# Half of the silu gate and of the convolution projected behind the first mix instead of ahead of it

### Which function is being tuned?

```python
h = x * (1.0 + scale1) + shift1
cb, cc, ch, q, k, v, r, glr = jnp.split(h @ w_in, offs, axis=-1)     # conv: 3 x 512 columns; r: 512
y_conv = cb * causal_depthwise_conv3(cc * ch, conv_w)
o = gla_chunked(q, k, v, log_a)                                      # 4 heads, chunks of 64
y_gla = rms_normalised(o) * gla_norm_g * silu(r)
y = concat(y_conv, y_gla) @ w_out
x1 = layernorm(alpha * x + (1.0 + gate1) * y)
h2 = x1 * (1.0 + scale2) + shift2
s = (h2 @ wq) . subkeys          # 8 heads, 2 x 128 scores; top 16 of each, top 16 of their 256 sums
out = layernorm(alpha * x1 + (1.0 + gate2) * sum_k softmax(top)_k * gelu(u[idx_k] . h2) * v[idx_k])
```

### What does the change do?

The tiles of the silu gate (10, 11) and of the first two convolution products (2, 4) now also give half jobs: tokens 0 to 255 ahead of the first mix, tokens 256 to 511 behind it. Since the ring has been filled anew by then, four tiles (10, 11, 2, 4) are loaded a second time. The three taps of the convolution become a function of their own; the gate of heads for tokens 256 to 511 is applied later (`gate_dense_half`). On VectorE, group 0 and half of group 1 now stand ahead of `add_x(2)`.

```diff
+        again = [10, 11, 2, 4]
+        again_slot = [1, 2, 3, 1]
...
-            elif n < len(tiles) - 4:
...
+            elif t in (q_tile, k_tile):
+                jobs += [(n, "q" if t == q_tile else "k", i, i, 0, SEQ) for i in range(2)]
             else:
-                kind = ("cb", "cc", "ch")[t // 2]
-                jobs += [(n, kind, 2 * (t % 2) + i, i, 0, HALF_SEQ) for i in range(2)]
-                later += [(n, kind, 2 * (t % 2) + i, i, HALF_SEQ, SEQ) for i in range(2)]
+                kind, first = kind_of(t)
+                jobs += [(n, kind, first + i, i, 0, HALF_SEQ) for i in range(2)]
+        for t in (3, 5, 1, 10, 11, 2, 4, 0):
+            n = len(tiles) + again.index(t) if t in again else tiles.index(t)
+            kind, first = kind_of(t)
+            later += [(n, kind, first + i, i, HALF_SEQ, SEQ) for i in range(2)]
...
-            sp.wait_ge(s_job, n_first + 6)
+            def load_win_again(i):
+
+                sp.wait_ge(s_job, n_first + (2, 4, 6, 8)[i])
+                col = WT * again[i]
+                sp.dma_start(w_ring[:, again_slot[i], :, :],
+                             w_in[:, col:col + WT].rearrange("(k p) c -> p k c", p=P)).then_inc(s_w[again_slot[i]], 16)
+
+            for i in range(4):
+                load_win_again(i)
+            sp.wait_ge(s_job, n_first + 10)
             sp.dma_start(wq[1], wq_tiles[1]).then_inc(s_wq[1], 16)
...
+            def gate_dense_half():
+                for hd in range(GH):
+                    dve.wait_ge(s_ja, read_by[n_first + 6 + hd][1])
+                    gate_output(hd, HALF_SEQ, SEQ).then_inc(s_mixd, 1)
...
             add_x(0)
             front(0)
-            conv_job(n_first)
-            conv_job(n_first + 1)
+            conv_job(n_first + 2)
+            conv_job(n_first + 3)
+            taps(2, HALF_SEQ, SEQ)
+            taps(3, HALF_SEQ, SEQ)
             first_select(0)
+            add_x(1)
+            front(1)
             conv_job(n_first + 4)
             conv_job(n_first + 5)
-            for s in range(3):
-                dot(0, s)
-            add_x(1)
-            front(1)
-            conv_job(n_first + 6)
-            conv_job(n_first + 7)
-            for s in range(3, 9):
+            for s in range(6):
                 dot(0, s)
             first_select(1)
+            for s in range(6, 11):
+                dot(0, s)
+            conv_job(n_first + 12)
+            conv_job(n_first + 13)
+            taps(0, HALF_SEQ, SEQ)
+            taps(1, HALF_SEQ, SEQ)
+            gate_dense_half()
+            dve.drain()
+            conv_job(n_first + 14)
+            conv_job(n_first + 15)
+            for s in range(11, TOPK):
+                dot(0, s)
+            group(1, 0, 8)
             add_x(2)
             front(2)
-            for s in range(9, 12):
-                dot(0, s)
+            group(1, 8, 11)
             add_x(3)
             front(3)
-            for s in range(12, TOPK):
-                dot(0, s)
-            for n in range(1, NF + LAG):
+            group(1, 11)
+            for n in range(2, NF + LAG):
                 group(n)
...
             project(n_first)
             project(n_first + 1)
             turn(0)
-            pe.wait_ge(s_lnz, 1)
             project(n_first + 2)
             first_query(0)
             project(n_first + 3)
             first_scores(0)
+            mix(1)
             project(n_first + 4)
             project(n_first + 5)
-            mix(1)
+            turn(1)
             project(n_first + 6)
+            first_query(1)
             project(n_first + 7)
-            front(1)
-            mix(2)
-            mix(3)
+            first_scores(1)
+            for j in range(8, 14):
+                project(n_first + j)
             pe.wait_ge(s_wq[1], 16)
             pe.wait_ge(s_qe, 2)
             half_query(1, 0, pc)
-            turn(2)
+            project(n_first + 14)
             pe.wait_ge(s_scr, 1)
+            pe.wait_ge(s_qe, 3)
             half_scores(1, bank[6], qT0[:, :, 0:DT]).then_inc(s_sc, 1)
+            project(n_first + 15)
+            mix(2)
+            mix(3)
+            turn(2)
             turn(3)
```

More of the change, by code:

```diff
@@ L121, in build @@
         gate_up = temps[0:RANK, 1792:2048]
-        cgate = h2f[:, :, :].rearrange("p h (c t) -> p c h t", c=CC)
         uconv = yf[:, :, :].rearrange("p h d -> p (h d)").rearrange("p (c t) -> p c t", c=CC)
@@ L126, in split @@
             return ap.rearrange("p (h t) -> p h t", h=2)
-        def cgate_of(i, lo, hi):
-            return cgate[:, i] if hi - lo == SEQ else cgate[:, i, lo // (SEQ // 2), :]
         q_ = mid[:, 0:1024].rearrange("p (c t) -> p c t", c=GP)
@@ L255, in build @@
         s_mix = sem("mix_ready")
+        s_mixd = sem("mix_of_dense_half_ready")
         s_wg = sem("w_out_rows_gated")
@@ L342, in build, with kind_of @@
         jobs, later = [], []
+        again = [10, 11, 2, 4]
+        again_slot = [1, 2, 3, 1]
+        def kind_of(t):
+            if t >= r_tile:
+                return "r", 2 * (t - r_tile)
+            return ("cb", "cc", "ch")[t // 2], 2 * (t % 2)
         for n, t in enumerate(tiles):
@@ L347, in build @@
                 jobs += [(n, "v", (t - v_tile, i), i, 0, SEQ) for i in range(2)]
-            elif n < len(tiles) - 4:
-                kind, first = {q_tile: ("q", 0), k_tile: ("k", 0), r_tile: ("r", 0), r_tile + 1: ("r", 2)}.get(
-                    t, (("cb", "cc", "ch")[t // 2 % 3], 2 * (t % 2)))
-                jobs += [(n, kind, first + i, i, 0, SEQ) for i in range(2)]
-            else:
-                kind = ("cb", "cc", "ch")[t // 2]
-                jobs += [(n, kind, 2 * (t % 2) + i, i, 0, HALF_SEQ) for i in range(2)]
-                later += [(n, kind, 2 * (t % 2) + i, i, HALF_SEQ, SEQ) for i in range(2)]
+            elif t in (q_tile, k_tile):
+                jobs += [(n, "q" if t == q_tile else "k", i, i, 0, SEQ) for i in range(2)]
+            else:
+                kind, first = kind_of(t)
[4 more added lines that the diff above has]
+            later += [(n, kind, first + i, i, HALF_SEQ, SEQ) for i in range(2)]
         n_first = len(jobs)
@@ L363, in build, with w_load @@
             read_by.append((e, counts[e]))
-        n_attn = sum(job[1] not in ("cb", "cc", "ch") for job in jobs)
-        job_bank = [j % 4 if j < n_attn else (j - n_attn) % 2 if j < n_first else (j - n_first) % (4 if j < n_first + 6 else 2)
+        n_attn = sum(job[1] not in ("cb", "cc", "ch") for job in jobs[:n_first])
+        job_bank = [j % 4 if j < n_attn else (j - n_attn) % 2 if j < n_first else (j - n_first) % 2
                     for j in range(len(jobs))]
         before = [max((m for m in range(j) if job_bank[m] == job_bank[j]), default=None) for j in range(len(jobs))]
-        first_job = [min(j for j, job in enumerate(jobs) if job[0] == n) for n in range(len(tiles))]
-        last_job = [max(j for j, job in enumerate(jobs) if job[0] == n) for n in range(len(tiles))]
+        n_loads = len(tiles) + len(again)
+        first_job = [min(j for j, job in enumerate(jobs) if job[0] == n) for n in range(n_loads)]
+        last_job = [max(j for j, job in enumerate(jobs) if job[0] == n) for n in range(n_loads)]
         def w_slot(n):
-            return (n - len(tiles)) % 4
+            return (n - len(tiles)) % 4 if n < len(tiles) else again_slot[n - len(tiles)]
+        def w_load(n):
+            return sum(w_slot(m) == w_slot(n) for m in range(n + 1))
         MT = 3 * KC
@@ L530, in gather_v @@
                     pool.wait_ge(s_vu, row - RV + 1)
+                    pool.nop(nofuse=True)
+                elif row == 0:
+                    pool.wait_ge(s_mixd, GH)
                     pool.nop(nofuse=True)
@@ L648, in copy_job @@
                 elif kind == "r":
-                    nc.scalar.activation(r_[:, i, :], src, ACT.Silu).then_inc(s_ja, 1)
+                    nc.scalar.activation(r_[:, i, lo:hi], src[:, 0:hi - lo], ACT.Silu).then_inc(s_ja, 1)
                 else:
-                    copy(cgate_of(i, lo, hi), split(src) if hi - lo == SEQ else src[:, 0:hi - lo]).then_inc(s_ja, 1)
+                    copy(uconv[:, i, lo:hi], src[:, 0:hi - lo]).then_inc(s_ja, 1)
             def square(hd):
@@ L664, in _ @@
                     gate_logs()
-                if j == n_attn - 3:
+                if j == n_attn - 5:
                     gate_exps()
@@ L677, in _ @@
             copy_job(conv + 6)
+            root(1)
             copy_job(conv + 7)
-            root(1)
             square(2)
@@ L749, in half_query @@
                 copy(dst, ps[:, :].rearrange("p (a t) -> p a t", a=2)[:, :, 0:DT]).then_inc(s_qe, 1)
+            copy_job(n_first)
             ln_root(1)
+            copy_job(n_first + 1)
             turned(0)
-            copy_job(n_first + 2)
             first_query(0)
-            copy_job(n_first + 3)
             exp_gathered(0)
@@ L758, in _ @@
             turned(1)
+            copy_job(n_first + 6)
```

(71 more changed lines are left out.)

### What does the profiler show before the change?

How to read it: one execution, slowest core, us unless ns; L and a number is a source line. 1 busy time by engine, 2 the same in 40 slices (tenths; PEclk the granted TensorE clock), 3 DMA queues, 4 the chain that set the end, 5 groups by cost and what they waited for, 6 DMA issues and landing times.

```text
span 1567.9 us, 16266 instructions
## 1 busy us (share of the span) xinstructions
PE 1388.3 (89%) x5099; PEld 911.5 (58%) x5099; DVE 1188.2 (76%) x2476; ACT 280.6 (18%) x618; POOL 685.3 (44%) x578
## 2 busy tenths in 40 slices
PE   2999999989999999999999867799999789999700
PEld 2474677555478888888888756644444334444300
DVE  4640364766899999999998799996776767676688
ACT  2313001012112121212121278800000000000001
POOL 1003200235865454545556610056556565666570
PEclk9999999999999999999999999999999989999955
DMA  9954111458999999999999920089999999999982
GB/s 341 409 191 162 54 41 42 160 205 304 320 322 403 375 382 372 375 376 387 403 407 399 409 100 1 1 319 409 409 409 409 408 409 401 409 402 409 347 303 112
DMA packets 138923, 474.12 MB, mean 302 GB/s; under 512 B 15019, under 2 KB 30933, under 8 KB 134741
## 3 DMA queue, kind: packets, MB, share of 16 engines
q0 software_dynamic: 75648, 274.24, 45.8%
q1 hardware_dynamic: 59334, 194.65, 32.2%
q10 hardware_dynamic: 3856, 4.19, 0.8%
HBM read 464.64 MB, written 8.39 MB: 302 GB/s over the span
## 4 chain that ended last, share of the span: by engine, by line
PE 52%; DMA 19%; DVE 17%; issue 5%; POOL 4%; DVEq 1%; ACT 1%; POOLq 0%; ACTq 0%
DMA rings<-in_peer_v,idx 18%; PE pc L1537 7%; PE pd L1537 7%; PE pa L1537 7%; PE pb L1537 7%; PE pa L1272 7%; DVE yf L1100 5%; DVE temps L1126 4%; POOL rings L501 4%; PE pb L1396 3%; PE pc L1457 3%; PE pa L1457 3%; DVE big L1137 2%; PE pb L1272 2%; DVE big L829 1%
## 5 line engine op out<-in xcount | busy, mean ns | idle before, releaser
L501 POOL DMA_INDIRECT rings<-in_peer_v,idx x256 | 306.0, 1195 | 468.3 <-DVE yf L1100 428.6
L501 POOL DMA_INDIRECT rings<-in_peer_u,idx x256 | 308.5, 1205 | 243.2 <-DVE idx L1011 103.2
L1100 DVE SCALAR_TENSOR_TENSOR yf<-rings,temps,yf 128x1024 f32<-128x1024 f32 x254 | 327.0, 1288 | 85.5 <-DMA rings<-in_peer_v,idx 82.9
L1076 DVE CUSTOM_DVE_ANT_0 rings<-rings,h2f 128x1024 f32<-128x1024 f32 x256 | 317.0, 1242 | 85.7 <-DMA rings<-in_peer_u,idx 83.6
L1565 PE MATMUL pa<-rings,big 128*128 128x512 f32 x256 | 122.3, 600 | 13.8 <-DMA rings<-in_peer_v 13.1
L1565 PE MATMUL pb<-rings,big 128*128 128x512 f32 x256 | 121.2, 596 | 0.0
L1565 PE MATMUL pb<-hT,big 128*128 128x512 f32 x256 | 120.3, 592 | 0.0
L1565 PE MATMUL pa<-hT,big 128*128 128x512 f32 x256 | 120.3, 592 | 0.0
L1272 PE MATMUL pa<-hT,big 128*128 128x256 f32 (+2 forms) x368 | 118.8, 481 | 0.0
L1537 PE MATMUL pc<-hT,rings 128*128 128x256 f32 x512 | 113.1, 379 | 0.0
L1537 PE MATMUL pd<-hT 128*128 128x256 f32 x512 | 113.1, 379 | 0.0
(11 more groups left out here) (227 smaller groups left out, 1630.5 us busy)
## 6 DMA issues: line engine op xcount, KB each, us to landing
rings<-in_peer_ut SPq DMA_DIRECT2D x64, 512.0 KB, 6.8
hT<-in_peer_ut SPq DMA_DIRECT2D x64, 512.0 KB, 6.9
rings<-in_peer_v SPq DMA_DIRECT2D x64, 512.0 KB, 6.8
hT<-in_peer_v SPq DMA_DIRECT2D x64, 512.0 KB, 6.7
big<-in_w_mod SPq DMA_DIRECT2D x24, 1024.0 KB, 10.5
big<-in_w_in SPq DMA_DIRECT2D x12, 1024.0 KB, 6.5
big<-in_wq_tiles SPq DMA_DIRECT2D x8, 1024.0 KB, 7.8
big<-in_w_out SPq DMA_DIRECT2D x1, 4096.0 KB, 16.5
```

The lines of the kernel that those rows point to most:

```text
L501: pool.indirect_dma_start(ring, None, table[:, :], bass.IndirectOffsetOnAxis(ap=idx_col, axis=0)).then_inc(landed, 16)
L1076: nc.vector.tensor_tensor_reduce(out=u, in0=u, in1=h2f[:, n % 2, :], scale=1.0, scalar=0.0, op0=ALU.mult, op1=ALU.add, accum_out=dots[:, n ...
L1100: nc.vector.scalar_tensor_tensor(out=y, in0=v, scalar=coef, in1=y, op0=ALU.mult, op1=ALU.add).then_inc(s_vu, 1)
```

### How long did it take before?

| what | before |
|---|---|
| median of 3 runs | 1563.01 us |
| the profiled execution's own time | 1569.97 us |
| its span in the profile | 1567.9 us |
| PE busy | 1388.3 us (89%) |
| DVE busy | 1188.2 us (76%) |
| POOL busy | 685.3 us (44%) |
| PE busy in 240 to 360 us | 110.8 of 120 us |
| PE busy in 420 to 900 us | 475.4 of 480 us |
| DVE busy in 420 to 900 us | 436.6 of 480 us |
| one mix, line 1396 (32 matrix products) | 13.7 us |
| one dot, line 1076 (mean of 256) | 1.24 us |
| one weighted sum, line 1100 (mean of 254) | 1.29 us |

### What happened to the run time?

Run time went up by 0.82%.

| | before | after |
|---|---|---|
| median of 5 runs | 1564.24 us | 1579.77 us |
| lowest to highest | 1562.57 to 1570.06 | 1577.69 to 1582.92 |
| profiled execution | 1569.97 | 1577.69 |
| its span | 1567.9 | 1576.0 |

The ratio is 1.0082, 95% interval 1.0063 to 1.0102: the change costs about 13 us (10 to 16 by the interval; the two medians of the table lie 15.5 us apart). The two profiled executions differ by only 8.1 us of span: that of before took nearly as long as the slowest of its five runs (1569.97 against 1570.06), that of after is its fastest.

A forecast was written before the change was run, and what follows sets the result against it. TensorE was taken to bound the kernel up to the dense gates. Query 2 12 us late less 3 us from full rings gave +9 us, the earlier mix perhaps worth 1 us more: 1571 us, range 1559 to 1579.

The forecast's parts named there:

- the first mix start 28 to 30 us earlier: Eight half jobs of about 3.45 us move behind the first mix, so it starts near 197 us instead of 226.5.
- the eight half jobs cancel that gain: Between first mix and query 2 TensorE has 27.6 us more to do; only idle time, at most 9 us, is won.
- VectorE's work between the last projection and the normalising of block 2: On VectorE ahead of `add_x(2)`: 13 dots of 1.24 us and a selection of about 10, some 29 us with gather waits.
- 18 in the sum: On VectorE after that work: `add_x(2)` and `front(2)` 7 us, three dots 4 us, block 3 another 7 us.
- Query 2 was forecast at 371 us: On TensorE: block 3 is normalised near 348 us, so query 2 comes near 371 us, 12 us late.
- VectorE's head start lost: On ScalarE `bundle(0)` (gelu of group 0) stands behind query 2, so VectorE loses its lead; no separate size given.
- VectorE's wait at the dense gates: At the dense gates, after the first stream starts, VectorE waits some 10 us.
- fuller rings: At the dense gates, full rings give back about 3 us of the delay.
- The sum: Whole kernel: query 2 12 us late, less 3 us from full rings, gives +9 us.

### Why was the prediction right, and where it was not?

The main cause of the measured outcome (ratio 1.0082, about 13 us slower) is the order of work on VectorE. In the changed kernel it reads the last projection at 297 us, then forms 13 dots and makes a selection before it normalises block 2. TensorE stands idle for 9.49 and 8.64 us, and query 2, behind which everything up to the dense weights follows at a fixed distance, starts at 369.8 instead of 359.2 us. With only that order changed, so that blocks 2 and 3 go first, the time was that of the old kernel (ratio 0.9996, 0.9979 to 1.0012). The old kernel with nothing but such an order, dots ahead of block 2, took 1.0100 of its time (1.0067 to 1.0133). The changed kernel with the four second loads left out stayed slow (1.0067, 1.0046 to 1.0087).

- The prediction had the first mix start 28 to 30 us earlier, near 197 us. It came 31.2 us earlier in the profiled execution, at 195.2 us; in the three other profiled kernels with the same program on TensorE up to there, at 197.2, 199.4 and 199.7 us.
- It had the eight half jobs cancel that gain, since TensorE does them later instead, so that only idle time of at most 9 us could be won. This held: with blocks 2 and 3 normalised first, and one wait of 6.25 us left of the two, from first mix to query 2 it took 161.9 us, the old 132.75 and 27.6 and 1.5 more, and nothing measurable was gained.
- It put VectorE's work between the last projection and the normalising of block 2 (`add_x(2)`) at 29 us with gather waits. It took 30.6 us (297.2 to 327.8). Two blocks and three dots then took 17.7 us (327.8 to 345.5), against 18 in the sum. Query 2 was forecast at 371 us and came at 369.8.
- It had VectorE's head start lost because the gelu of group 0 stands behind query 2 on ScalarE. It was lost (at 360 us VectorE had finished 30 dots against 22 in the old kernel, at 400 us 35 in both), but a step sooner: GpSimd stood 36.4 us at its first load of the scores that ScalarE parks in memory, which TensorE makes just ahead of query 2, and VectorE stood idle for 32.0 us behind that, until 381 us. This step named the wrong queue. The Trainium skill, "TensorE: Matmul & The Clock Gate", under "Architectural detail: the array is 16× 32×32, not 1× 128×128", has the queues of ScalarE and VectorE as strictly first in, first out, and that of GpSimd too, for each of its Q7 cores; the trace agrees, with no gather issued in those 36.4 us.
- It put VectorE's wait at the dense gates at some 10 us, having read only that in group 8 (1.69 us in the old kernel). It was 14.3 us in all: 4.94 us in group 8, and 6.17 and 3.19 us at two earlier gates, where the old kernel did not wait.
- It took off 3 us for fuller rings. From query 2 to the end of the span the two profiles give 1208.7 and 1206.2 us, so 2.5 us came back, 1.1 of them by the dense weights. That fuller rings gave them is not shown: over all six profiled kernels this stretch takes 1205.3 to 1210.2 us.
- The sum was +9 us, and the two profiles show +8.1. But the runs show more, about 13 us (10 to 16), so the total was forecast too low by some 4 us. 1563.01 x 1.0082 gives 1575.8 us against the 1571 forecast; the median after, 1579.77 us, is 0.8 us over the top of the range, while the runs of the old kernel also came out higher in later series (median 1567.99).

What the sum lacks is not isolated. One part that the profiles show is TensorE's own pace, which the prediction took as constant. The windows of the changed kernel and, below, of the one with blocks 2 and 3 first (busy time and count of PE, of its weight loads, of DVE, ACT and POOL, then granted clock, DMA share, GB/s):

```profile
150.00:200.00 50.00, 50.00 (x238) 39.04 (x238) 33.04 (x35) 6.96 (x11) 4.56 (x2) 1.00 0.09 32
...
340.00:372.00 32.00, 24.68 (x98) 19.35 (x99) 8.35 (x14) 4.64 (x7) 0.00 (x0) 0.78 0.29 106
```

```profile
150.00:200.00 50.00, 50.00 (x224) 39.92 (x224) 29.64 (x31) 6.95 (x11) 3.81 (x2) 0.90 0.09 32
...
340.00:372.00 32.00, 31.31 (x109) 21.54 (x110) 14.13 (x34) 3.41 (x5) 9.00 (x9) 0.91 0.62 204
```

Up to 290 us these kernels run the same program. In 150 to 200 us the profiled execution of the changed kernel was granted the full clock (1.00, that is 2.4 GHz throughout) and reached the first mix at 195.2 us. The three experiments that share its program up to there show 0.90, 0.93 and 0.90, and reached it 2.0 to 4.5 us later. The execution that was profiled is also the fastest of the five; its granted clock over the whole span was 0.952, that of the others 0.950. So the profile shows the change some 2 to 4.5 us too good. On the other side the profiled execution of the old kernel took 5.7 us more than the median of its five runs, and where it lost them is not shown. That the two together make up the difference between 8.1 and 13 us fits the numbers, but stays open.

### What carries over to other kernels?

Work moved behind a milestone does not vanish: if the same engine must still do it before the next milestone, only idle time that it fills is won, here nothing measurable. When a change re-orders one engine's queue, look for what other engines wait for in it and put that first; here two normalisations of 7 us each stood behind 13 dots and a selection, and cost 13 us. Before counting on a lead, look for entries of other queues that wait for the slower side: here one load on GpSimd used up VectorE's lead of eight dots. Whether a lead that lasts would have paid was not tested.

### What did the runs show of the hardware?

- After a pause TensorE was slow for a while. The 32 products of 256 columns of the half query behind block 3 took 9.91 us in the changed kernel, after pauses of 9.49 and 8.64 us, 10.23 us with blocks 2 and 3 first, after one of 6.25 us, and 8.69 us in the old kernel, after one of 4.49 us; the same products took 7.07 us where no pause stood ahead of them. The two cases in the old kernel (timeline of PE):

```profile
321.80 7.07 PE L1437 MATMUL pc<-hT,big 128*128 128x256 f32 x32
...
339.25 8.69 PE L1437 MATMUL pc<-hT,big 128*128 128x256 f32 x32 [1.11 <-ACT hT L588]
```

  The granted clock of 340 to 372 us was 0.78 in the changed kernel and 0.96 in the old one, a mix of the levels 1.2 and 2.4 GHz. The Trainium skill, "TensorE: Matmul & The Clock Gate", "Part 1: The HAM clock gate", has the throttled clock as the default and activity as what releases it; these rows agree.
- The clock also fell where the profile shows TensorE busy all the time: in the attention, whose products of 64 rows and at most 128 columns stand between the half jobs, it was 0.90 in one profile and 1.00 in another of the same program over 150 to 200 us. What made it fall in one execution and not in the other is not shown. Two slow half jobs there and a fast one between them (timeline of PE of the kernel with blocks 2 and 3 first); the granted clock was 0.68 in 164 to 171 us and 1.00 in 171 to 175 us:

```profile
165.05 5.43 PE L1324 MATMUL pa<-hT,big 128*128 128x256 f32 x16
...
171.17 3.62 PE L1324 MATMUL pa<-hT,big 128*128 128x256 f32 x16
178.31 5.41 PE L1324 MATMUL pa<-hT,big 128*128 128x256 f32 x16
```

- Cutting a job of 512 columns into two of 256 cost TensorE next to nothing: from one start to the next a half job takes 3.45 us (the mix follows the half job at 191.79 us at 195.24), a whole one 6.87 us (in the old kernel one starts at 73.33 us and the next products at 80.20).
